# Retention/GLU and the first output projection built as one program instead of two

## The edit

`retention_glu` and `combine` become one program, `retention_combine`, with one set of semaphores and no barrier in between. Tensors of `combine` are laid over tensors of the retention part that are dead by then: rows 0 to 7 of the split weights over the GLU's input `h_hi`/`h_lo`, three staging slots over its weight tiles, the first token tiles over the second buffers of the retention. Rows 0 to 7 and token tiles 0 and 1 are loaded and split inside the last tile's iteration and the sample tokens' chain; rows 8 to 15 after it. TensorE multiplies rows 0 and 1 behind the sample tokens' last state read, then does their transposes (now in bank 4), then rows 2 to 7 for both tiles, then rows 8 to 15 of tile 0 and of tile 1. The low-part products of a row are no longer held back by three rows. `turn(NT)`, the cross terms of the sample tokens' rotation, moves into the last iteration, and the transposes of the last tile's first half move ahead of the sample tokens' `turn_v`. The loop over tiles 2 to 16 is that of `combine`.

```diff
-def combine(nc, tag, mix, n_k, w_out, x_in, x_out, norm_w):
 ...
-def retention_glu(nc, a, z, y_dram, mix, out_p, out_s):
 ...
+def retention_combine(nc, a, z, y_dram, mix, out_p, out_s, w_out, x_in, x_out, norm_w):
 ...
+    NK = 16
+    EARLY = KD
 ...
+        top_hi, top_lo = c_right("wo_hi0", [P, KD, COLS[0]], F32R), c_right("wo_lo0", [P, KD, COLS[0]], F32R)
+        staging = [c_right(f"staging{i}", [P, D]) for i in range(3)]
+        m_hi0, m_lo0 = c_right("m_hi0", [P, NK, P], F32R), c_right("m_lo0", [P, NK, P], F32R)
+        m_raw1 = c_right("m_raw1", [P, NK, P])
+        m_hi1, m_lo1 = c_right("m_hi1", [P, NK, P], F32R), c_right("m_lo1", [P, NK, P], F32R)
+        m_raw0 = c_right("m_raw0", [P, NK, P])
+        low_hi, low_lo = c_left("wo_hi1", [P, KD, D], F32R), c_left("wo_lo1", [P, KD, D], F32R)
+        xi, xo = [c_left(f"xi{i}", [P, D]) for i in range(2)], [c_left(f"xo{i}", [P, D]) for i in range(2)]
+        stat = [c_left(f"stat{i}", [P, 3]) for i in range(2)]
+        c_eps = c_left("eps", [P, 1])
+        m_raw, m_hi, m_lo = [m_raw0, m_raw1], [m_hi0, m_hi1], [m_lo0, m_lo1]
+        wrow, xn = staging[0], staging[1:3]
         slots = [x[:] for x in staging + xi + xo]
+        psum = [ps[:, 6:8, :], ps[:, 0:2, :]]
+        def wo(part, k):
+            top, low = (top_hi, low_hi) if part == 0 else (top_lo, low_lo)
+            return top[:, k, 0:D] if k < KD else low[:, k - KD, :]
+        def slot_of(k):
+            return k % 3 if k < 11 else k - 8 if k < 15 else 2
+        def slot_loads(k):
+            return sum(slot_of(r) == slot_of(k) for r in range(k + 1))
 ...
+                    sp.wait_ge(rot_done, NT)
+                    sp.wait_ge(stored[0], 16)
+                    for par in range(2):
+                        sp.wait_ge(g_stored[par], store_count(KD + par))
+                    sp.dma_start(m_raw[0][:], mix["z"][0, :, :, :]).then_inc(m_ld[0], 16)
                     raw_free(NT - 2)
                     sp.dma_start(raw[0][:, :, 0:NS], z["zs"][:, 0:24, :]).then_inc(ld[0], 16)
 ...
+            def load_row_out(k):
+                sp.dma_start(slots[slot_of(k)], w_out[k * P:(k + 1) * P, :]).then_inc(wo_ld[slot_of(k)], 16)
             sp.wait_ge(w_lo_done, N_G)
             sp.dma_start(s_state[2], a["ret_s0"][2]).then_inc(s_ld[2], 16)
+            sp.wait_ge(blk_done, block_no(N_G - 1, 0))
+            for k in range(2):
+                load_row_out(k)
+            sp.wait_ge(blk_done, block_no(N_G, 0))
+            load_row_out(2)
             store_strip(N_G - 1)
             sp.dma_start(s_state[3], a["ret_s0"][3]).then_inc(s_ld[3], 16)
+            sp.wait_ge(st_mm, NT)
+            sp.dma_start(m_raw[1][:], mix["z"][1, :, :, :]).then_inc(m_ld[1], 16)
+            sp.wait_ge(wo_lo_done, 1)
+            load_row_out(3)
             store(NT - 1)
             sp.wait_ge(state_done, NT + 1)
             sp.dma_start(out_p, state[:]).then_inc(p_stored, 16)
+            for k in range(4, 11):
+                sp.wait_ge(wo_lo_done, k - 2)
+                load_row_out(k)
             sp.wait_ge(mix_done, 2 * NT + 1)
             sp.dma_start(mix["zs"][:, 0:8, :], gate[0][:, :, 0:NS]).then_inc(stored[0], 16)
-            sp.wait_ge(stored[0], 16 * (NT // 2 + 1))
+            sp.wait_ge(p_stored, 16)
             sp.wait_ge(stored[1], 16 * (NT // 2))
             for par in range(2):
                 sp.wait_ge(g_stored[par], store_count(N_G + par))
-            sp.wait_ge(p_stored, 16)
+            sp.wait_ge(stored[0], 16 * (NT // 2 + 1))
+            for k in range(11, NK):
+                if k == NK - 1:
+                    sp.wait_ge(wo_lo_done, 9)
+                load_row_out(k)
+            sp.wait_ge(wo_lo_done, NK)
+            sp.dma_start(wrow[:], norm_w.unsqueeze(0).broadcast_to([P, D])).then_inc(c_const_ld, 16)
+            for par in range(2):
+                sp.dma_start(xi[par][:], x_in["x"][par, :, :]).then_inc(x_ld[par], 16)
 ...
+            def high_row(k):
+                if k == 0:
+                    act.wait_ge(blk_done, block_no(N_G, 0))
+                if k == EARLY:
+                    act.wait_ge(mix_done, 2 * NT + 1)
+                    act.wait_ge(s_stored, 16 * RH)
+                act.wait_ge(wo_ld[slot_of(k)], 16 * slot_loads(k))
+                act.activation(wo(0, k), slots[slot_of(k)], ACT.Copy).then_inc(wo_hi_done, 1)
+            def high_tokens(par):
+                act.wait_ge(m_ld[par], 16)
+                act.activation(m_hi[par][:], m_raw[par][:], ACT.Copy).then_inc(m_hi_done, 1)
             for r in range(4):
 ...
                     sigmoid(g, 0)
+                if k == NT:
+                    act.wait_ge(gate_done, NT)
+                    act.wait_ge(sc_mm, NT)
+                    high_tokens(0)
                 sigmoid(g, 1)
+                if k == NT:
+                    high_row(0)
+                    high_row(1)
                 if g == LAST_A:
                     sigmoid(g, 2)
                 deviation(k - 1, P)
 ...
+            def store_own(h):
+                act.wait_ge(kv_done, (h + 1) * (NS // 2))
+                act.dma_start(out_s[h], s_state[h]).then_inc(s_stored, 16)
+            high_row(2)
             take_v(NT, NS)
             silu(NT, NS)
-            for h in range(RH):
-                act.wait_ge(kv_done, (h + 1) * (NS // 2))
-                act.dma_start(out_s[h], s_state[h]).then_inc(s_stored, 16)
+            high_row(3)
+            act.wait_ge(sc_done, NT)
+            high_tokens(1)
+            store_own(0)
+            high_row(4)
+            high_row(5)
+            store_own(1)
+            high_row(6)
+            store_own(2)
+            high_row(7)
+            store_own(3)
             deviation(NT, NS)
-            act.wait_ge(s_stored, 16 * RH)
+            for par in range(2):
+                act.sem_inc(x_st[par], CREDIT)
+                act.sem_inc(xn_st[par], CREDIT)
+            for k in range(EARLY, NK):
+                high_row(k)
+            act.wait_ge(c_eps_set, 1)
+            act.wait_ge(wo_lo_done, NK)
 ...
+            def low_row(k):
+                dve.wait_ge(wo_hi_done, k + 1)
+                dve.tensor_tensor(wo(1, k), slots[slot_of(k)], wo(0, k).bitcast(F32), ALU.subtract)\
+                    .then_inc(wo_lo_done, 1)
+            def low_tokens(par):
+                dve.wait_ge(m_hi_done, par + 1)
+                dve.tensor_tensor(m_lo[par][:], m_raw[par][:], m_hi[par][:].bitcast(F32), ALU.subtract)\
+                    .then_inc(m_lo_done, 1)
+            dve.sem_inc(m_lo_done, 2)
 ...
                     post(g, 0)
-                if k < NT:
-                    turn(k, P)
+                turn(k, P if k < NT else NS)
                 if g % KD == 0:
                     post(g, 0)
+                if k == NT:
+                    low_tokens(0)
                 post(g, 1)
                 if g == LAST_A:
                     post(g, 2)
                 if k >= 2:
                     mix_o(k - 2, 1)
+                if k == NT:
+                    low_row(0)
                 dve.wait_ge(o_mm, k)
                 moments(k - 1, P)
 ...
-            turn(NT, NS)
+            low_row(1)
             for half in range(2):
 ...
+            low_row(2)
             for h in range(RH):
                 dve.wait_ge(s_ld[h], 16)
                 for c in range(NS // 2):
+                    if c == 2 and h < 2:
+                        low_row(3 + h)
                     dve.wait_ge(kv_mm, h * (NS // 2) + c + 1)
                     s = s_state[h][:, 2 * c:2 * c + 2, :]
                     dve.scalar_tensor_tensor(out=s, in0=s, scalar=gammas[h],
 ...
                                              op0=ALU.mult, op1=ALU.add).then_inc(kv_done, 1)
                 if h + 2 < RH:
                     own_keys(h + 2)
+                if h == 0:
+                    dve.wait_ge(stored[1], 16 * (NT // 2))
+                    low_tokens(1)
+                else:
+                    low_row(4 + h)
 ...
-            dve.tensor_tensor(gate[0][:, :, 0:NS], ps[:, 1, 0:8 * NS].rearrange("p (s c) -> p s c", c=NS),
+            dve.tensor_tensor(gate[0][:, :, 0:NS], ps[:, 4, 0:8 * NS].rearrange("p (s c) -> p s c", c=NS),
                               gate[0][:, :, 0:NS], ALU.mult).then_inc(mix_done, 1)
+            for k in range(EARLY, NK):
+                low_row(k)
+            dve.wait_ge(stored[0], 16 * (NT // 2 + 1))
+            dve.wait_ge(p_stored, 16)
+            dve.memset(c_eps[:], RMS_EPS).then_inc(c_eps_set, 1)
+            dve.sem_inc(sum_done, 2)
 ...
+            def rows(ks, pars):
+                for k in ks:
+                    pe.wait_ge(wo_lo_done, k + 1)
+                    for par in pars:
+                        if k == 0:
+                            pe.wait_ge(m_lo_done, par + 3)
+                            if par == 0:
+                                pe.wait_ge(ev_done, block_no(N_G, 0))
+                            else:
```

(189 more changed lines are left out.)

43 lines of the change are left out of this document (21 added, 22 removed).

## The program it belongs to

```python
def even_mixer(h, pos, s_ret, ..., glu_w, glu_b, w_out):
    z = h @ w_in
    q, k, v, g_a, u, g_b = jnp.split(z, SPLIT0, axis=-1)
    ...
    o_ret, s_ret_new = retention(q, k, v, s_ret)      # chunks of 128 tokens, 4 heads, 128 x 256 state
    a_out = head_group_norm(o_ret, gn_w) * jax.nn.silu(g_a)
    y5 = jax.nn.gelu(y5)                              # y5: output of the S5 scan
    y5 = y5 * jax.nn.sigmoid(y5 @ glu_w + glu_b)
    b_out = y5 * jax.nn.silu(g_b)
    out = jnp.concatenate([a_out, b_out], axis=-1) @ w_out     # 2048 -> 1024
    ...
x = x + mix; h = rms_norm(x, norm_w[1])               # handed to layer 1
```

## The kernel as it stood

| | |
|---|---|
| median of 3 runs | 3284.72 us |
| span of the profiled execution | 3286.6 us |
| TensorE (PE) busy | 3094.7 us, 94% of the span |
| VectorE (DVE) busy | 1500.8 us, 46% |
| ScalarE (ACT) busy | 1046.8 us, 32% |
| GpSimd (POOL) busy | 1078.8 us, 33% |
| DMA | 442.86 MB, mean 135 GB/s |

### Its profile

One profiled execution on the slowest core, in us unless ns is written; L12 is line 12 of the kernel. 1 busy time (PEld: TensorE's weight loads), 2 busy tenths in 40 slices (PEclk: granted clock), 3 DMA queues, 4 the chain that ended last, 5 costly groups with the idle time before them and its releaser, 6 DMA issues. The chain is left out here.

```text
span 3286.6 us, 45918 instructions
## 1 busy us (share of the span) xinstructions
PE 3094.7 (94%) x16972; PEld 2711.6 (83%) x16972; DVE 1500.8 (46%) x2880; ACT 1046.8 (32%) x1751; POOL 1078.8 (33%) x672
## 2 busy tenths in 40 slices
PE   7999899799999789897899989999999999997999
PEld 6999899688888589684688859999988888886886
DVE  7999344305430188874422212133345444445442
ACT  4111122312211155551311110024454443456741
POOL 2222222122222255560122102344434433345531
PEclk9999999899999889997899989999999989997899
DMA  5433655355542356653533222343333333333333
GB/s 138 102 123 125 199 160 178 103 133 154 171 142 92 135 194 203 209 169 118 218 128 125 105 98 86 97 152 102 116 122 130 101 131 103 126 110 124 136 118 111
DMA packets 376188, 442.86 MB, mean 135 GB/s; under 512 B 46264, under 2 KB 315192, under 8 KB 366832
## 3 DMA queue, kind: packets, MB, share of 16 engines
q1 hardware_dynamic: 277648, 373.05, 35.5%
q10 hardware_dynamic: 98400, 67.91, 6.7%
HBM read 285.26 MB, written 159.81 MB: 135 GB/s over the span
## 5 line engine op out<-in xcount | busy, mean ns | idle before, releaser
L796 PE MATMUL p_psum<-p_h_hi,p_w_hi 128*128 128x344 f32 (+1 forms) x1600 | 568.2, 355 | 0.0
L796 PE MATMUL p_psum<-p_h_hi,p_w_lo 128*128 128x344 f32 (+1 forms) x1600 | 562.2, 351 | 0.0
L796 PE MATMUL p_psum<-p_h_lo,p_w_hi 128*128 128x344 f32 (+1 forms) x1600 | 560.9, 351 | 0.0
L2483 PE MATMUL p_psum<-p_h_hi,p_w_hi 128*128 128x344 f32 (+1 forms) x1280 | 464.0, 362 | 8.4 <-DVE p_h_lo L2220 3.4
L2483 PE MATMUL p_psum<-p_h_lo,p_w_hi 128*128 128x344 f32 (+1 forms) x1280 | 456.5, 357 | 0.0
L2483 PE MATMUL p_psum<-p_h_hi,p_w_lo 128*128 128x344 f32 (+1 forms) x1280 | 456.4, 357 | 0.0
L380 POOL CAST p_w_hi<-p_w_raw 128x1024 fp32r<-128x1024 f32 x80 | 90.2, 1128 | 814.8 <-PE p_psum L796 671.3
L796 PEld LDWEIGHTS p_psum<-p_h_hi,p_w_hi 128*128 128x128 f32 x1600 | 302.9, 189 | 36.5 <-issue 9.3
L796 PEld LDWEIGHTS p_psum<-p_h_hi,p_w_lo 128*128 128x128 f32 x1600 | 302.8, 189 | 29.1
L796 PEld LDWEIGHTS p_psum<-p_h_lo,p_w_hi 128*128 128x128 f32 x1600 | 302.8, 189 | 28.5
L2238 DVE COPY p_out<-p_psum 128x344 f32<-128x344 f32 (+1 forms) x160 | 93.5, 586 | 482.3 <-PE p_psum L2483 482.2
(11 more groups left out here) (346 smaller groups left out, 6023.6 us busy)
## 6 DMA issues: line engine op xcount, KB each, us to landing
p_w_raw<-in_w_in SPq DMA_DIRECT2D x144, 512.0 KB, 4.9
z<-p_out ACTq DMA_DIRECT2D x64, 512.0 KB, 3.5
z<-p_out SPq DMA_DIRECT2D x64, 512.0 KB, 3.2
p_raw<-z SPq DMA_DIRECT2D x32, 1024.0 KB, 5.5
rg_raw<-z SPq DMA_DIRECT2D x16, 1536.0 KB, 7.9
c_m_raw<-m SPq DMA_DIRECT2D x16, 1024.0 KB, 7.2
u_s<-p_out SPq DMA_DIRECT2D x128, 73.0 KB, 2.9
p_shared<-u_s SPq DMA_DIRECT2D x32, 292.0 KB, 5.2
```

Of the source, the lines that this page charges most:

```text
L796: ins = pe.matmul(bank, wv[par][:, k, :], h[:, k, c0:c0 + n], start=(k == 0 and j == 0), stop=(k == KD - 1 and j == 2))
L2483: ins = pe.matmul(bank, wv[par][:, k, :], h[:, k, c0:c0 + n], start=(k == 0 and j == 0), stop=(k == KD - 1 and j == 2))
```

## Timing with the edit

Run time stayed within half a per cent, down by 0.41%.

| | us |
|---|---|
| before, median of 4 runs | 3284.73 |
| after, median of 4 runs | 3273.36 (3271.24 to 3275.48) |
| ratio after / before | 0.9959, 95% interval 0.9946 to 0.9971 |
| span of the profiled execution | 3273.6, against 3286.6 before |

The account below looks back on a forecast made before the run. The prediction took TensorE to bound the kernel, standing idle or starved where the change acts. It summed 29 us of waits and about 2.4 of clock to 31.5, less about 5 for the chain: 26.5 us saved, 3258 us, range 3250 to 3267.

Parts of the forecast that it names:

- The idle time between the programs goes: Between sample tokens' last state read and tile loop: TensorE waits go, loop starts near 1592.5 instead of 1621.7, 29 us.
- clock 0.69: Stretch from 1620 us: 27 products at this clock instead of 46 at full clock; about 2.4 us more saved.
- Row 0 is queued behind a 1 MB state load and stands ahead of the last tile's moments: Head of sample tokens' chain: row 0 lands near 1500 to 1501, holding the moments about 8 to 9 us.
- the sum: Whole kernel: 31.5 us gained less about 5 lost, so 26.5 us saved, 3258 us.
- the added splits: Other inserted splits, 1.2 us each: mostly fit idle VectorE time and add 0 to 2 us.
- The 4 us that the earlier rotation and transposes were to give back: Sample tokens' chain: they give back about 4 us of the moments' delay, so state products start about 4 us later.
- 46 products in 10 us make 0.217 us each: Output projection at full clock: 0.217 us a product, so the 192 products of tiles 0 and 1 take 41.7 us.
- The products run after the change as they did before: Output projection, unwritten: 192 products of tiles 0 and 1 priced at 41.7 us, with no term for a slower pace.
- The strongest way to the slower side: Chain heads: row loads and splits hold four, 8 to 9 us each, and once ahead; 3295 us; slower had chance 0.02.

## Review

### Why the prediction was right in direction and wrong in size

The kernel went from 3284.7 to 3273.4 us; 3258 us were forecast. It is faster because TensorE no longer stands idle between the two programs: the first product of the output projection starts 11.0 us earlier, and two waits behind it, of 1.6 and 6.3 us, are gone. The main cause of the shortfall is that the 1632 wide products of the merged output projection start 233.3 ns apart on average instead of 226.7 ns, because the new memory layout changed the distance in SBUF between their two operands (the weights that stream through TensorE and the token tile that is loaded ahead). With 88 unused elements and a tighter packing of eight weight rows, which make all these distances multiples of 256 bytes, the same merged program took 3261.8 us, 11.6 us less. With 32 unused bytes between the operands of the old kernel, the old kernel took 3298.5 us against 3285.6 us.

- *The idle time between the programs goes.* Right. Of TensorE's waits, the 11.8 us for the first row behind the barrier and the 6.3 us for GpSimd's split of tile 2 are not in the trace after; the first product starts at 1555.75, right behind the last state read, where it started at 1566.74 before. At 1620 us, where the old loop was at clock 0.69, the new one is at full clock; that start cost the old loop about 2 us (328.4 us between its first and last product, 1440 products at 226.7 ns make 326.4).
- *Row 0 is queued behind a 1 MB state load and stands ahead of the last tile's moments.* Right, and close in size. Its high part started at 1501.37 us (forecast: landing near 1500 to 1501), the moments moved by 8.5 us (forecast 8 to 9), the sample tokens' state products by 4.9 us (forecast about 4), the end of the chain by 6.0 us (forecast 4 to 6, 5 in the sum). Counted from the last GLU product, which started 0.7 us earlier after the change, the last two are 5.6 and 6.7 us. With the loads of the first two rows issued earlier and nothing else changed, VectorE's 9.8 us wait went, the projection started 10.0 us sooner after the last GLU product, and the kernel took 3261.2 us. So the loss was that of the place of the load, not of the added splits. The 4 us that the earlier rotation and transposes were to give back show in that run too: its state products come 15.9 us after the last GLU product, 3.6 us sooner than in the old kernel (19.5).
- *46 products in 10 us make 0.217 us each.* Wrong: a window's count includes products that only reach into it from either side. Starts 51 products apart give 0.2267 us, so 192 products are 43.5 us, not 41.7: 1.8 us of the gain was never there. (The forecast's terms also add up to a loop start at 1592.3, not 1592.5; nothing hangs on that.)
- *The products run after the change as they did before.* This step wasn't written out, and it failed. The sum priced the 192 products of tiles 0 and 1 at the old pace and put the change of the 1440 of the loop at nothing, without a reason, though every operand had a new place. At 6.67 ns each, 1632 products are 10.9 us.
- The sum, mended: 26.7 us forecast (3284.7 to 3258), less 10.9 for the pace, 1.8 for the rate misread and 1.7 for the chain (6.7 instead of 5), is 12.3 us. From the last GLU product to the last product of the projection the traces show 459.4 us before and 446.9 after, 12.4 us less. The medians differ by 11.4 us; the rest is within the spread of the runs.
- *The strongest way to the slower side, chain heads held four times by loads.* It didn't come about. Later rows were there in time: VectorE's low parts stood between the state updates with no wait for a row after row 0.

With both losses taken back, the merged program took 3253.4 us, 31 us under the 3284.7 us of the kernel before. The idea was worth what was forecast and more; its layout and one load's place took 20 us of it. That it then passes the forecast of 3258 us doesn't make the forecast right: that one already counted about 5 us of loss for the place of the load, and none for the pace.

TensorE's pace before the change also differs from the Trainium skill. Its page "TensorE: Matmul & The Clock Gate", section "Back-to-back issue gap", puts a stream of weight loads and 512-column matmuls at about 131 ns a matmul, and the gap of isolated ones at full clock at about 216 ns. This case's traces agree with neither: these fp32r products, each with its weight load, start 226.7 ns apart at best, and the measurement decides.

### What to carry to other kernels

When a change re-lays SBUF, price the same products anew. Compare start to start over many of them, before and after, at the same granted clock; a 3% slower pace shows in no list of waits. Try to keep the distance between the stationary and the moving operand of wide fp32r products a multiple of 256 bytes, for each pair of rows: here a 32 byte pad between two tensors cost 0.3% of the kernel, and 88 unused elements on one side with tighter rows won 11 us back. When two executions are compared by times from the start of the span, first look at how far apart they already are ahead of the change: here it was 2.0 us in one pair. And when work is slipped into an in-order engine ahead of a chain's link, issue its load so early that it can't be what the link waits for.

### What the runs showed of the hardware that was not expected

The pace of a stream of 512-wide fp32r products depends on how far apart their two operands lie in a partition; moving both together changed nothing. Fast, 226.7 ns: distances that are multiples of 512 bytes (the kernel before, also with both operands 32 or 128 bytes further) and of 256 (rows 0 to 7 of the merged kernel with its operands moved, and row 0 of the merged kernel as changed, once its pace had settled over the first five products). Slow, 233.3 ns: 32 bytes off, whichever operand was moved, and 64 bytes off, in the old kernel. The merged kernel's rows 8 to 15, 96 bytes over a multiple of 256, took 234.3 ns, and its row 4, at an odd multiple of 128, 233 ns. Its row 2, 64 bytes over a multiple of 256, took 229 ns, so the cost isn't the same for all distances, and no run shows what sets it.

The slow pace isn't rare. In the kernel before, the 512-wide products of the GLU and of the other programs start 232.5 to 232.8 ns apart on average (gaps over 300 ns left out); only the first output projection ran at 226.7. No run moved their operands, so whether that pace has the same cause is open.

Why the distance matters is open too. That it comes from the weight load of the next product reading while the current one streams is a guess that fits, since the traces show the next product's weight load (1556.09 to 1556.28 us in the merged kernel) within the time of the current product, which started at 1556.08; no run shows it. On this the Trainium skill, "TensorE: Matmul & The Clock Gate", section "Part 2: What happens when you issue a matmul", says that two independent read ports keep a weight load from taking bandwidth from the running matmul. The runs here show that the placement of the stationary operand alone changed the pace, 226.7 to 233.3 ns, and that moving the other one along undid it. That doesn't sit easily with full independence, though no run shows that the ports are where it arises.
